# Column halves on two partition halves: the own-token products of a hybrid block, with a new order of transfers

**Profiler page.** How to read it: one execution, slowest core, us unless ns; L and a number is a source line. 1 busy time by engine, 2 the same in 40 slices (tenths; PEclk the granted TensorE clock), 3 DMA queues, 4 the chain that set the end, 5 groups by cost and what they waited for, 6 DMA issues and landing times.

```text
span 184.4 us, 2435 instructions; the slowest of 8 cores (177.6 to 184.4 us)
## 1 busy us (share of the span) xinstructions
PE 150.7 (82%) x896; PEld 108.2 (59%) x896; DVE 132.4 (72%) x300; ACT 74.4 (40%) x126; POOL 5.7 (3%) x20
## 2 busy tenths in 40 slices
PE   4339799999999899999999962798329999999940
PEld 2039486767768799496746841136127786794510
DVE  2069899999999999997890073017688997582593
ACT  2094244443359000015372476009963233337320
POOL 3000000000020420000000000000000000000000
PEclk9999999999999999999999997569955579999996
DMA  6899999999955999994000019990999901000002
GB/s 154 190 284 326 345 336 317 340 327 296 365 201 185 276 286 274 366 308 194 0 0 4 0 21 293 263 327 16 329 315 331 380 15 49 2 0 4 0 0 57
DMA packets 7247, 35.83 MB, mean 194 GB/s; under 512 B 1922, under 2 KB 2178, under 8 KB 3908
## 3 DMA queue, kind: packets, MB, share of 16 engines
q1 hardware_dynamic: 7090, 35.63, 60.9%
q10 hardware_dynamic: 146, 0.06, 0.2%
HBM read 35.42 MB, written 0.26 MB: 194 GB/s over the span
## 4 chain that ended last, share of the span: by engine, by line
PE 49%; DVE 21%; DMA 10%; ACT 9%; issue 9%; ACTq 0%; SPq 0%; DVEq 0%
DMA raw<-w_p 6%; PE ps L1013 6%; PE ps L1202 5%; DVE raw L627 5%; DMA cols_sb<-cols 4%; PE ps L1024 4%; PE ps L1034 4%; PE ps L1025 4%; PE ps L1072 4%; PE ps L1102 4%; PE ps L980 4%; PE ps L1211 3%; DVE a_lo L642 3%; PE ps L1191 3%; DVE xn L635 3%
## 5 line engine op out<-in xcount | busy, mean ns | idle before, releaser
L994 PE MATMUL ps<-h_hl,a_hi 128*128 128x512 f32 x96 | 30.2, 396 | 2.4 <-DVE h_hl L647 2.4
L994 PEld LDWEIGHTS ps<-h_hl,a_hi 128*128 128x128 f32 x96 | 17.5, 188 | 8.2 <-DVE a_lo L642 3.0
L627 DVE CUSTOM_DVE_ANT_0 raw<-raw,c_b,cols_sb 128x1024 f32<-128x1024 f32 x16 | 19.9, 1280 | 0.0
L994 PE MATMUL ps<-h_hl,a_lo 128*128 128x512 f32 x48 | 18.7, 390 | 0.0
L1013 PE MATMUL ps<-raw,h_own 128*64 128x512 f32 x48 | 14.9, 758 | 4.3 <-DMA raw<-w_p 4.3
L1024 PE MATMUL ps<-hi,h_hl 128*128 128x256 f32 x64 | 16.6, 299 | 0.7 <-DVE lru_x L673 0.7
L1025 PE MATMUL ps<-hi,h_hl 128*128 128x256 f32 x64 | 15.6, 283 | 0.0
L507 ACT ACTIVATE sc_sb<-sc_sb,negmax 128x512 f32<-128x512 f32 x8 | 5.7, 719 | 21.2 <-DVE negmax L880 21.2
L1024 PEld LDWEIGHTS ps<-hi,h_hl 128*128 128x128 f32 x64 | 12.2, 191 | 1.5 <-issue 1.5
L880 DVE CUSTOM_DVE_ANT_0 sc_sb<-ps,bias 128x512 f32<-128x512 f32 x8 | 5.5, 686 | 10.4 <-PE ps L1191 10.4
L1202 PE MATMUL ps<-diag,sc_sb 128*128 128x128 f32 x64 | 12.0, 345 | 1.0 <-DVE diag L889 1.0
(11 more groups left out here) (225 smaller groups left out, 274.0 us busy)
## 6 DMA issues: line engine op xcount, KB each, us to landing
raw<-w_p SPq DMA_DIRECT2D x12, 1024.0 KB, 13.1
raw<-ada SPq DMA_DIRECT2D x8, 1024.0 KB, 14.5
w<-w SPq DMA_DIRECT2D x2, 2048.0 KB, 16.3
raw<-gate_w SPq DMA_DIRECT2D x4, 1024.0 KB, 13.7
a_raw<-w_a SPq DMA_DIRECT2D x8, 384.0 KB, 15.6
xn<-x_t SPq DMA_DIRECT2D x4, 512.0 KB, 8.5
bd<-w_rg SPq DMA_DIRECT2D x4, 64.0 KB, 9.8
x_res<-x_own SPq DMA_DIRECT2D x1, 256.0 KB, 3.2
```

Source lines behind the costliest of these rows:

```text
L627: v.tensor_tensor_reduce(out=r[:, part], in0=r[:, part], in1=c_b[:], scale=0.5, scalar=b_col[:, part, k:k + 1], op0=ALU.mult, op1=ALU.add, ...
L994: last = mm(dst, w[k % A_HL][:, cols], a[:, k, :], start=(k == 0 and n == 0), stop=(k == KC - 1 and n == 2))
```

**Old kernel.**

| what | us |
|---|---|
| timed executions | 187.38, 188.19, 186.33; median 187.38 |
| span of the profiled execution, slowest core | 184.4 |
| spans of the eight cores | 177.6 to 184.4 |
| PE, DVE, ACT busy | 150.7, 132.4, 74.4 |

**Computes.**

```python
mod = silu(c) @ w_ada + b_ada                    # shift, scale, gate
h = rms_norm(x, norm_g) * (1 + scale) + shift
x_lru, z_lru, q, k_cmp, v_cmp, k_slc, v_slc, k_win, v_win, gate_logits, z_nsa = split(h @ w_in)
h_lru = rg_lru(causal_depthwise_conv(x_lru, conv_w, conv_b), ...)   # 4 taps, then a linear scan
y_lru = rms_norm(h_lru, g_out_lru) * silu(z_lru)
qh, ks, kw = rms_norm(q, g_q), rms_norm(k_slc, g_k_slc), rms_norm(k_win, g_k_win)   # per head, 64 wide
o = sigmoid(gate_logits) * (o_compressed, o_selected, o_window)     # 8 query heads, 2 key heads, summed
y_nsa = rms_norm(o, g_out_nsa) * silu(z_nsa)
out = x + gate * (concatenate([y_lru, y_nsa]) @ w_out)
```

**Change tried.** Own-token products put output columns 0 to 511 (or 0 to 255) on partitions 0 to 63 and the other half on 64 to 127, with every k added up in place; the host orders the columns so that z and q need only transposes. Elementwise work on outputs then covers 128 rows of half the columns, and the two stores go out from two queues. Products with the identity become `transpose`. The LRU norm's root is taken per token and applied at the end, on ScalarE. `c_row` and `cols` go first in the SyncE queue, the last squares of x are made by VectorE, the sums over slices are mostly added on VectorE instead of TensorE. One convolution tap, the own-token copy and the row scale move from VectorE to ScalarE. LRU's z comes before attention's, in other slots, and gate weights 1 to 3 come later. `HEAT` and `WARM` are products whose results nobody reads. A new small product (`lru_start`) zeroes the decay at the first token of the sequence. The core of it:

```diff
-PKV, PQ, PZN, PZL, PO, NP = (0, 3), 1, 4, 6, 8, 12
-ITEMS = [("ada", k) for k in range(KC)] + [("w", 0), ("w", 3), ("w", 1), ("w", 2), ("w1", 0), ("w1", 1), ("gate", 0), ("gate", 1),
-                                           ("w", 4), ("w", 5), ("w", 6), ("w", 7), ("gate", 2), ("w", 8), ("w", 9), ("gate", 3), ("w", 10), ("w", 11)]
+PKV, PQ, PZL, PZN, PO, NP = (0, 3), 1, 4, 6, 8, 12
+ITEMS = [("ada", k) for k in range(KC)] + [("w", 0), ("w", 3), ("w", 1), ("w", 2), ("w1", 0), ("w1", 1), ("gate", 0), ("w", 4), ("w", 5),
+                                           ("w", 6), ("w", 7), ("w", 8), ("w", 9), ("gate", 1), ("gate", 2), ("gate", 3), ("w", 10), ("w", 11)]
 ITEM_OF = {it: n for n, it in enumerate(ITEMS)}
-ITEM_SLOTS = [(k % 4,) for k in range(KC)] + [(0,), (1,), (4,), (5,), (2, 3), (11, 12), (10,), (0,), (13,), (14,), (8,), (9,), (10,), (6,), (7,),
-                                              (1,), (2,), (3,)]
+ITEM_SLOTS = [(k % 4,) for k in range(KC)] + [(0,), (1,), (4,), (5,), (2, 3), (11, 12), (10,), (8,), (0,), (9,), (1,), (13,), (14,), (2,), (3,),
+                                              (11,), (6,), (7,)]
 HI_SLOT = {0: 8, 3: 9}
 A_RAW, A_HL = 5, 3
-WARM = 8
+WARM, HEAT = 4, 12
+X_PARTS = ((0, 2), (2, 4), (4, 6), (6, 8))
 UNITS = 2 * PAIRS
...
     def sync_program(sp):
-        for n in range(4):
-            sp.dma_start(xn[:, 2 * n:2 * n + 2, :], x_t[:, 2 * n:2 * n + 2, :]).then_inc(x_in[n], 16)
+        sp.dma_start(c_row[:], c_dram).then_inc(c_in, 16)
+        sp.dma_start(cols[:], cols_dram).then_inc(cols_in, 16)
+        for n, (k0, k1) in enumerate(X_PARTS):
+            sp.dma_start(xn[:, k0:k1, :], x_t[:, k0:k1, :]).then_inc(x_in[n], 16)
...
-                for k in range(p - 1 if p else 0, p if p < KC - 1 else KC):
-                    if k >= A_RAW:
-                        sp.wait_ge(a_lo_ready, k - A_RAW + 1)
-                    sp.dma_start(a_raw[k % A_RAW][:], w_a[k]).then_inc(a_in[k % A_RAW], 16)
+                if p >= A_RAW:
+                    sp.wait_ge(a_lo_ready, p - A_RAW + 1)
+                sp.dma_start(a_raw[p % A_RAW][:], w_a[p]).then_inc(a_in[p % A_RAW], 16)
...
-        for n in range(4):
+        for n, (k0, k1) in enumerate(X_PARTS):
             act.wait_ge(x_in[n], 16)
             if n >= 2:
                 act.wait_ge(x_sqsum, n - 1)
-            sc.activation(sq[n % 2][:], xn[:, 2 * n:2 * n + 2, :], ACT.Square).then_inc(x_sq, 1)
+            if n == 3:
+                k0 = k1 - 1
+            sc.activation(sq[n % 2][:, 0:k1 - k0], xn[:, k0:k1, :], ACT.Square).then_inc(x_sq, 1)
+        def row_scale(k):
+            act.wait_ge(mod_step, 2 * k + 1)
...
+        row_scale(0)
         for k in range(KC):
             act.wait_ge(t_ready, k + 1)
             sc.activation(h_hi[:, k, :], xn[:, k, :], ACT.Identity, bias=mod[:, k, 0:1]).then_inc(h_hi_ready, 1)
             if k + 1 < KC:
+            sc.activation(h_own[:, k, :], xn[:, k, S0:S], ACT.Identity, bias=mod[:, k, 0:1]).then_inc(own_ready, 1)
+            if k + 1 < KC:
+                row_scale(k + 1)
+        for ct in range(CT):
+            act.wait_ge(lru_x_ready, ct + 1)
+            sc.activation(lru_h[:, ct, :], lru_x[:, ct, TAPS - 1:TAPS - 1 + S], ACT.Identity, scale=cols_a[:, ct, R_CW + TAPS - 1:R_CW + TAPS],
+                          bias=cols_a[:, ct, R_CB:R_CB + 1]).then_inc(cb_ready, 1)
...
         act.wait_ge(g24_mm, 1)
-        sc.activation(g24[:], bank(B_G24)[:, 0:NG], ACT.Copy).then_inc(g24_out, 1)
+        sc.activation(gates[:].rearrange("p r a -> p (r a)"), bank(B_G24)[:, 0:NBR * PAIRS], ACT.Tanh, scale=0.5).then_inc(g24_tanh, 1)
         piece_wait(act, PQ + 1)
-        sc.activation(q_raw[:], bank(B_Q), ACT.Copy).then_inc(q_out, 1)
-        act.wait_ge(g24_turned, 1)
...
         act.wait_ge(o_ss, 1)
-        sc.activation(root[0:OWN, 0:1], ps[0:OWN, B_OSS, 64:65], ACT.Sqrt, scale=1.0 / LRU, bias=eps[0:OWN, 0:1]).then_inc(rs_root, 1)
...
+        for n in range(3):
+            dve.wait_ge(x_sq, n + 1)
+            v.tensor_tensor(sq_sum[:, n, :], sq[n % 2][:, 0, :], sq[n % 2][:, 1, :], ALU.add).then_inc(x_sqsum, 1)
+            if n:
+                dve.wait_ge(x_sqsum, n + 1)
+                link(v.tensor_tensor(sq_sum[:, 0, :], sq_sum[:, 0, :], sq_sum[:, n, :], ALU.add))
+        dve.wait_ge(x_in[3], 16)
+        link(v.tensor_tensor(sq[1][:, 1, :], xn[:, 6, :], xn[:, 6, :], ALU.mult))
+        v.tensor_tensor(sq_sum[:, 0, :], sq_sum[:, 0, :], sq[1][:, 1, :], ALU.add).then_inc(x_sqsum, 1)
...
-            dve.wait_ge(mod_step, 2 * k + 1)
-            v.scalar_tensor_tensor(out=s1[:, k:k + 1], in0=mod[:, k, 1:2], scalar=1.0, in1=ng_col[:, k:k + 1],
-                                   op0=ALU.add, op1=ALU.mult).then_inc(s1_ready, 1)
...
-        dve.wait_ge(cb_step, 2)
-        modulate(0)
         for k in range(KC):
-            if k + 1 < KC:
-                modulate(k + 1)
+            modulate(k)
-        dve.wait_ge(h_hi_ready, KC)
-        v.tensor_tensor(h_own[:], h_hi[:, :, S0:S].bitcast(F32), h_lo[:, :, S0:S].bitcast(F32), ALU.add).then_inc(own_ready, 1)
-        for p in PKV:
-            v.tensor_tensor(**low(dve, p)).then_inc(lo_done, 1)
+        v.tensor_tensor(**low(dve, PKV[0])).then_inc(lo_done, 1)
         link(v.memset(lru_x[:, :, 0:3], 0.0))
         dve.wait_ge(xlru_done, 1)
         for ct in range(CT):
             v.tensor_tensor(lru_x[:, ct, 3:S + 3], bank(B_X[ct]), keep[:], ALU.mult).then_inc(lru_x_ready, 1)
+        v.tensor_tensor(**low(dve, PKV[1])).then_inc(lo_done, 1)
...
-        rsqrt(rs, ms, nt[:])
+        dve.wait_ge(q_sum, 1)
+        rsqrt(rs_kq[:], ss_kq[:], nt[:])
-        rsqrt(rs_q[:], ss_q[:], nt[:, 0:PAIRS])
-        for e in range(2):
-            rows = slice(e * HD, e * HD + HD)
-            v.tensor_tensor(qn[rows], ps[rows, B_QM, :].rearrange("p (h e d) -> p h e d", e=2, d=HD)[:, :, e, :],
+        v.tensor_tensor(qn[:].rearrange("p c (k d) -> p (c k) d", d=HD), bank(B_Q)[:, 0:256].rearrange("p (g d) -> p g d", d=HD),
+                        rs_kq[:, 4 * T:].unsqueeze(2).broadcast_to([P, PAIRS, HD]), ALU.mult).then_inc(qn_ready, 1)
...
-        v.tensor_tensor(y[:, 0:CT, :], y_f[:], lru_h[:, :, S0:S], ALU.mult).then_inc(yl_ready, 1)
+        v.tensor_tensor(y[:, 0:CT, :], z_t[1][:], lru_h[:, :, S0:S], ALU.mult).then_inc(yl_ready, 1)
...
-        def lru_share(half):
-            cols = slice(half * 512, half * 512 + 512)
-            dve.wait_ge(lo_out, half + 1)
-            v.tensor_tensor(base[:, cols], ps[0:OWN, B_OUTL[half], :], base[:, cols], ALU.add).then_inc(lru_out, 1)
-            dve.wait_ge(lru_out, 2 * half + 1)
-            v.tensor_tensor(base[:, cols], base[:, cols], g_bc[:, cols], ALU.mult).then_inc(lru_out, 1)
-            dve.wait_ge(lru_out, 2 * half + 2)
-            v.tensor_tensor(base[:, cols], base[:, cols], x_res[:, cols], ALU.add).then_inc(base_ready, 1)
-        lru_gated(0)
-        lru_share(1)
-        lru_gated(1)
-        for half in range(2):
-            cols = slice(half * 512, half * 512 + 512)
-            dve.wait_ge(lo_out, 2 + half + 1)
-            link(v.tensor_tensor(res[:, cols], ps[0:OWN, B_OUTN[half], :], t_lo[:, cols], ALU.add))
-            dve.wait_ge(gate_bc, 2)
-            link(v.scalar_tensor_tensor(out=res[:, cols], in0=res[:, cols], scalar=rs_o, in1=g_bc[:, cols], op0=ALU.mult, op1=ALU.mult))
-            dve.wait_ge(base_ready, half + 1)
-            v.tensor_tensor(res[:, cols], res[:, cols], base[:, cols], ALU.add).then_inc(res_ready, 1)
+        piece_wait(dve, PO + 1)
+        dve.wait_ge(gate_bc, 1)
+        v.scalar_tensor_tensor(out=base[:], in0=bank(B_OUTL), scalar=rs_y[:, 0:1], in1=g_bc[:], op0=ALU.mult, op1=ALU.mult).then_inc(lru_out, 1)
+        dve.wait_ge(lru_out, 1)
+        dve.wait_ge(xres_in, 32)
+        v.tensor_tensor(base[:], base[:], x_res[:], ALU.add).then_inc(base_ready, 1)
+        dve.wait_ge(rs_root, 7)
+        link(v.reciprocal(rs_y[:, 1:2], rs_y[:, 1:2]))
+        dve.wait_ge(out_mm, 2)
+        link(v.scalar_tensor_tensor(out=res[:], in0=bank(B_OUTN), scalar=rs_y[:, 1:2], in1=g_bc[:], op0=ALU.mult, op1=ALU.mult))
+        dve.wait_ge(base_ready, 1)
+        v.tensor_tensor(res[:], res[:], base[:], ALU.add).then_inc(res_ready, 1)
...
+        for n in range(HEAT):
+            mm(bank(B_HID)[:, n % 2 * P:n % 2 * P + P], ones[:], blocks[:], start=True, stop=True)
+        for n in range(2):
+            if n:
+                pe.wait_ge(x_sqsum, 4)
+            else:
+                pe.wait_ge(x_sq, 4)
+            squares = sq_sum[:, 0] if n else sq[1][:, 0]
             for t in range(T):
-                last = mm(bank(B_SS)[:, 64 + t:65 + t], sq_sum[:, n, t * P:(t + 1) * P], ones[:, 0:1], start=(n == 0 and t == 0),
...
-        def own_project(b, p0, halves=(0, 1)):
-            for half in halves:
+        def own_project(b, p0):
+            for half in range(2):
                 item_wait(pe, ("w", p0 + half))
```

(114 more changed lines are left out.)

191 lines of the change are left out of this document (90 added, 101 removed).

**Outcome.** Faster: a run takes 5.1% less time than it did.

The changed kernel takes 180.34 us, the median of 6 executions (176.09 to 181.09), against 186.86 us for the kernel before, median of 6. The ratio is 0.9494, with a 95% interval of 0.9361 to 0.9627: 5.1% faster, about 9.5 us. The plain median stands higher than this ratio says because in four of the six executions two cores of one die ran at a lower TensorE clock; the ratio leaves those out. The profiled execution took 180.63 us, with a span of 178.5 us on core 7 and of 172.0 to 173.2 us on cores 0 to 5; the page is that of core 7, and what follows it reads cores 0 to 5.

What follows compares the result with a forecast made beforehand. Bounds: small-step chain to about 20 us, VectorE until the key and value products, TensorE until 108 us, then a transfer and attention's exchanges between engines; terms sum to 14 us, 11 us taken, giving 176.0 us, range 171.0 to 182.0.

Steps and rivals of the forecast that it cites:

- The end: At the tail, both column halves in one 128-row tile leave two VectorE operations after the product, without copy: 2.5 us.
- The middle: On full TensorE at the key and value products, identity products become transposes and the query halves' merge goes: about 2.5 us.
- The z pieces: At 108 us, two z pieces go into slots free since the first key piece, so z runs at once: 5 us.
- its way to a slower kernel: Reordered queue brings gate weights late, ScalarE's row scales hold up VectorE: 191 us; slower by over 1% 0.04.
- The start: Before the key products: first modulation about 4 us earlier, VectorE relieved of 1.9 us; 2.5 of 3.3 us taken.
- bound by the weight stream: At the start, only 2.5 of 3.3 us counted, since the weight stream is already near 320 GB/s.
- The z turn and smaller sums: After 108 us: the z turn of 1.73 us shrinks to a few tenths, with smaller sums 1.5 us.
- The 3 us allowed for giving back: Of the 14 us sum, 11 us taken: ScalarE's decay and root from 123 to 135 us stay, clock near half after.

**Why the prediction was right on the time, and which of its steps was not.**

Forecast was 176.0 us, 171.0 to 182.0, from a sum of 14 us cut to 11 us. Measured were 180.34 us; the ratio of like executions, 0.9494, makes it 9.5 us less than before. The main cause is everything in the change but the new order of the transfers: with the old order and the old slots put back into the changed kernel it took 177.69 us (ratio 0.9576), so 7.9 us of the gain stayed. It is a row of steady savings on the path that sets the end. By the traces' means the way from the gate product to the end fell from 18.0 to 14.8 us, which is the largest, the stage of key and value products from 45.2 to 43.4 us, the way to its first product from 62.4 to 61.1 us, and the stage between the third turn of attention (the third of eight diagonals that VectorE makes for it) and the gate product from 28.4 to 27.4 us. The stretch from the last key product to the third turn gave only 1.0 us more (26.7 to 25.7 us). These 8.3 us are the fall of the mean span, 180.7 to 172.4 us. Slowest core against slowest core it is about 10 us, 184.4 us against 174.0 and 174.7 us in the two fastest executions.

**The end, forecast 2.5 us: right.** The forecast was that both column halves in one tile of 128 rows leave two operations of VectorE after the last product, and no copy. From the last product's input to the end is 13.0 us before (171.4 to 184.4, core 1) and 10.5 us after (161.9 to 172.4, core 0). With the new end alone put into the kernel before, the way from gate product to end is 14.6 us instead of 18.0. That segment also holds the gate product, whose two halves run side by side in 1.1 instead of 1.9 us.

**The middle, forecast 2.5 us: 1.8 us.** The forecast was that products with the identity become transposes and a merge of the query halves goes. TensorE is busy for nearly all of the stage (42.99 of 43.00 us on core 0), so what leaves it counts. With products instead of transposes the stage grew by 1.2 us. The Trainium skill ("TensorE: Matmul & The Clock Gate", Terms) calls the transpose mode 4 times faster for FP32; here a key transpose takes 0.87 / 8 = 0.11 us against 1.79 / 8 = 0.22 us, twice as fast.

**The z pieces, forecast 5 us: the step that failed.** "Now two of them go into slots free since the first key piece, so z can run at once: 5 us." z did run at once, and the second turn came 3.9 us sooner (12.5 against 16.4 us after the last key product). But in the same queue gate weight 1 had moved from ahead of these pieces to behind four later ones, and VectorE, which adds it up ahead of the LRU's input and of the third turn, then waited 2.5 to 6.6 us for it; 2.9 us of the 3.9 were given back before the third turn. The prediction named late gate weights only as its way to a slower kernel and put no price on them in the likeliest case. The new order as it stood was worth about 1.5 us: with the old order in the changed kernel the ratio was 0.9576 instead of 0.9494, within each other's intervals, and with the new order alone in the kernel before it was 0.9912, 1.6 us. With only gate weight 1 asked for four pieces earlier, the changed kernel took 170.84 us (ratio 0.9242), so this one wait cost it about 4.7 us ((0.9494 - 0.9242) x 186.9). The stretch from the last key product to the third turn was then 21.6 us, 5.1 us less than before: the forecast 5 us were there to be had, and the place of one weight in the queue took four of them.

**The start, forecast 2.5 us: 1.3 us at the first key product, and for another reason.** The first modulation after the root was to come 4 us earlier, as the columns now lead the queue. They do, and in the mean the first squares start at 7.9 us instead of 10.3 us; but on core 0 the last x piece lands only at 13.2 us (10.22 us after its issue), and in the mean ScalarE's root and the modulation behind it start only 1.2 us earlier. As modulation 0 now stands there too, the last slice is normalised 0.7 us later than before (53.8 against 53.1 us). What gained is the shorter way behind that slice: VectorE no longer makes the own-token sum and the low part of the second key piece before the LRU input (`lru_x`), for which the first key product waits. On core 0, before and then changed:

```profile
52.33 0.75 DVE xn L635
...
60.83 0.69 DVE lru_x L673
```

```profile
53.53 0.67 DVE xn L634
...
59.99 0.69 DVE lru_x L667
```

It is 8.5 us there before and 6.5 us after; this part was not tried alone. Moving modulation 0 under the products again, a saving of 2.5 us on VectorE by the forecast's reckoning, left the time at 176.37 us (ratio 0.9507): VectorE then waited for `ada` pieces on every core, 0.2 to 3.6 us, and TensorE's products stood last in the chain. The prediction's bound by the weight stream was the right idea, applied too weakly.

**The z turn and smaller sums, forecast 1.5 us: 1.0 us in the mean, 1.6 us between the best cores.** The transposing of z fell from 1.73 to 0.44 us, the LRU sum from 1.03 to 0.56 us; the value products became a little slower (0.87 to 1.02 us for 0.75 to 0.90 us at full clock, 8 instructions of 128 columns instead of 16 of 64). The stage takes 28.1 us on the best cores before and 26.5 us on the best after; the rest of the mean is TensorE's time at half clock.

**The 3 us allowed for giving back** (14 to 11 us) were needed, as 14 us became 9.5. The reason given, ScalarE's decay and root, was not the one. Of the z pieces' 5 us, 4.0 us were missing before the third turn, and with gate weight 1 earlier they came back, while decay and root had stayed: VectorE waited 0.64 us for the root. That the gain came within 2 us of the forecast is therefore in part luck: the allowance happened to cover a loss that it was not made for.

**What to carry to other kernels.**

When a queue is reordered to feed one consumer, follow what moved behind: the instruction on another engine that needs it, and what stands after that instruction in program order. Price the new wait from the queue's rate and number of pieces ahead of it, on several cores, since here it was 2.5 us on one and 6.6 us on another. For an own-token product of half the rows, different output columns on the two partition halves were worth most here in the serial end (3.4 us with the new end alone), where each elementwise operation and copy stands alone on the path.

**What the runs showed of the hardware.**

TensorE's granted clock rose and fell again in the first 30 us of the changed kernel. Windows of core 0; columns are the window, then busy time and count of TensorE, its loads, VectorE, ScalarE and GpSimd, granted clock, DMA share, GB/s:

```profile
10.00:14.00 4.00, 0.48 (x5) 0.29 (x3) 3.12 (x5) 2.47 (x4) 0.00 (x0) 0.81 1.04 267
14.00:18.00 4.00, 4.00 (x19) 4.00 (x20) 1.21 (x3) 1.72 (x4) 0.00 (x0) 0.50 0.96 332
18.00:22.00 4.00, 3.08 (x9) 1.51 (x8) 3.98 (x7) 1.21 (x3) 0.00 (x0) 0.50 0.99 332
22.00:26.00 4.00, 2.44 (x6) 1.99 (x7) 4.00 (x7) 1.98 (x4) 0.00 (x0) 0.50 0.99 317
26.00:30.00 4.00, 4.00 (x12) 3.13 (x11) 4.00 (x6) 2.16 (x4) 0.00 (x0) 0.55 1.01 354
```

After its `HEAT` products it idled 3.5 us for the last squares, and the granted clock stood at 0.50, the 1.2 GHz level, until after 29 us. In the kernel before the same windows all show 1.00, and so do the slices of its page, but the durations say otherwise. The same two kinds of product in both kernels (count, then shortest, median and longest in ns, and when the first and last started): the one-column products of the kernel before, of the changed kernel (both core 0) and of the changed kernel with gate weight 1 early (core 2, granted clock 1.00 from 13.7 to 15.4 us); then the 128-column products whose results nobody reads, before and changed, core 0.

```profile
L980 PE MATMUL ps<-ones,sq_sum x32: 352/352/373, 11.4 to 18.0; 128*128 128x1 f32 x32
L964 PE MATMUL ps<-ones,sq x8: 352/352/373, 13.9 to 15.4; 128*128 128x1 f32 x8
L964 PE MATMUL ps<-ones,sq x8: 250/250/271, 13.7 to 14.5; 128*128 128x1 f32 x8
L1001 PE MATMUL ps<-blocks,ones x16: 274/275/421, 21.6 to 23.8; 128*128 128x128 f32 x16
L956 PE MATMUL ps<-blocks,ones x24: 275/421/582, 5.9 to 10.1; 128*128 128x128 f32 x24
```

At 1.00 a one-column product takes 250 ns and at 0.50 it takes 352 ns, as all of them do in the kernel before: that kernel too was at half clock there, and its full clock began among the 128-column products, which fall from 421 to 275 ns between 21.6 and 23.8 us. So the 1.00 of its rows ahead of that is not to be believed. In the changed kernel the `HEAT` products make the same step before 10.1 us, and the clock is lost again in the wait. This agrees with the Trainium skill ("TensorE: Matmul & The Clock Gate", Part 1), by which an idle array is gated down to 1.2 GHz and activity releases it. That the full clock came back later than before, after 29 us instead of within 23.8 us on core 0, cost the changed kernel nothing that can be seen, as VectorE ended last there (on the page's core TensorE still waited 0.5 us for `lru_x` before the first key product); with modulation 0 early it was TensorE that ended last. The `HEAT` products, meant to keep the clock up, ended 3.5 us too early to reach the next work; no run leaves them out, so what they gain or cost is not shown.
